# Stick-breaking attention in a two-block kernel: six pairs' lower parts move to GpSimd, and the first pair's scores and sums move into the value projection

**Profiler page.** The page is one execution under the profiler, slowest core; times in us unless marked ns, Lnnn a source line. Parts: engine busy times, 40 slices in busy tenths (PEclk is TensorE's granted clock), DMA queues, the critical chain, the costliest instruction groups (busy, mean ns, idle before and its releaser), DMA issues.

```text
span 2354.0 us, 31502 instructions
## 1 busy us (share of the span) xinstructions
PE 2319.3 (99%) x12981; PEld 1988.0 (84%) x12981; DVE 1065.6 (45%) x1543; ACT 907.5 (39%) x1347; POOL 1086.6 (46%) x812
## 2 busy tenths in 40 slices
PE   8999999999999999999999999999999999999997
PEld 6767888888888988778888888889999999999886
DVE  3147755622210614867465222117676446754403
ACT  4324643522222425945434222225344334322321
POOL 5423844444455452048335444554445444544452
PEclk9999999999999999999999999999999999999999
DMA  4211422223232242324123322333211222232332
GB/s 164 90 63 63 160 73 75 96 90 99 91 107 99 97 132 77 87 82 160 63 72 99 99 94 95 100 98 114 66 45 64 90 91 89 90 98 90 99 99 72
DMA packets 69055, 219.69 MB, mean 93 GB/s; under 512 B 9840, under 2 KB 14064, under 8 KB 68912
## 3 DMA queue, kind: packets, MB, share of 16 engines
q1 hardware_dynamic: 64160, 214.26, 28.2%
q10 hardware_dynamic: 4752, 3.42, 0.5%
HBM read 207.29 MB, written 2.10 MB: 89 GB/s over the span
## 4 chain that ended last, share of the span: by engine, by line
PE 92%; DVE 5%; ACT 2%; issue 1%; DMA 1%; SPq 0%; DVEq 0%; ACTq 0%
PE ps L439 74%; PE ps L558 6%; PE ps L935 2%; PE ps L973 1%; PE ps L719 1%; PE ps L743 1%; PE ps L633 1%; DVE x L1687 1%; PE ps L880 1%; PE ps L836 1%; DMA w_land<-in_units 1%; PE ps L852 1%; PE ps L857 1%; DVE acc L1766 1%; PE ps L463 1%
## 5 line engine op out<-in xcount | busy, mean ns | idle before, releaser
L2413 POOL TENSOR_TENSOR w_lo<-w_land,w_hi 128x512 fp32r<-128x512 f32 x768 | 1045.7, 1389 | 1151.8 <-ACT w_hi L1070 1151.2
L439 PE MATMUL ps<-u_hi,w_hi 128*128 128x512 f32 (+3 forms) x2360 | 754.8, 346 | 13.1 <-DVE u_lo L1666 12.7
L439 PE MATMUL ps<-u_lo,w_hi 128*128 128x512 f32 (+3 forms) x2360 | 751.0, 344 | 0.0
L439 PE MATMUL ps<-u_hi,w_lo 128*128 128x512 f32 (+3 forms) x2360 | 748.4, 343 | 0.0
L1070 ACT ACTIVATE w_hi<-w_land 128x1024 fp32r<-128x1024 f32 x384 | 400.8, 1050 | 249.2 <-DMA w_land<-in_units 246.4
L439 PEld LDWEIGHTS ps<-u_hi,w_hi 128*128 128x128 f32 x2360 | 420.3, 188 | 76.4 <-DVE u_lo L1666 15.1
L439 PEld LDWEIGHTS ps<-u_lo,w_hi 128*128 128x128 f32 x2360 | 417.8, 188 | 56.4 <-issue 1.2
L439 PEld LDWEIGHTS ps<-u_hi,w_lo 128*128 128x128 f32 x2360 | 418.4, 188 | 54.9
L439 PE MATMUL ps<-hid_hi,w_hi 128*128 128x512 f32 (+1 forms) x594 | 220.2, 371 | 0.0
L439 PE MATMUL ps<-hid_lo,w_hi 128*128 128x512 f32 (+1 forms) x594 | 219.7, 370 | 0.0
L439 PE MATMUL ps<-hid_hi,w_lo 128*128 128x512 f32 (+1 forms) x594 | 219.4, 369 | 0.0
(11 more groups left out here) (354 smaller groups left out, 3244.2 us busy)
## 6 DMA issues: line engine op xcount, KB each, us to landing
w_land<-in_units SPq DMA_DIRECT2D x384, 512.0 KB, 3.4
x<-in_xT SPq DMA_DIRECT2D x4, 528.0 KB, 7.0
arena<-in_memT ACTq DMA_DIRECT2D x2, 1024.0 KB, 6.1
outT<-x SPq DMA_DIRECT2D x16, 128.0 KB, 1.7
sb_split<-sb_split SPq DMA_DIRECT2D x14, 128.0 KB, 2.5
sb_q_lo<-sb_q_lo SPq DMA_DIRECT2D x13, 128.0 KB, 2.3
sb_split<-sb_q_lo SPq DMA_DIRECT2D x8, 128.0 KB, 3.0
sb_k_lo<-sb_split SPq DMA_DIRECT2D x6, 128.0 KB, 3.1
```

The source lines that it names most:

```text
L439: ins = pe.matmul(ps[:, bank, at:at + c1 - c0], w, rhs(k, c0, c1)[which], start=first and h == 0, stop=last and h == 2)
L2413: pool.tensor_tensor(w_lo[:, u % LAND, half], w_land[:, u % LAND, half], w_hi[:, u % RING, half].bitcast(F32), ALU.subtract).then_inc(*uni ...
```

**Old kernel.**

- median of 3 runs: 2352.88 us
- profiled execution: 2355.29 us, span 2354.0 us
- mean granted clock: 0.997 of full speed
- PE busy: 2319.3 us (99%)
- DVE, ACT, POOL busy: 1065.6 us (45%), 907.5 us (39%), 1086.6 us (46%)
- stick-breaking from the second pass of `sb_v` to the last `times_v`: 899 to 1026 us of the span

**Computes.**

```
z = einsum('bhtd,bhsd->bhts', qb, kb) * scale
log_1m = where(strict, log_sigmoid(-z), 0.0)
suffix = cumsum(log_1m, reverse) - log_1m
a = where(strict, exp(log_sigmoid(z) + suffix), 0.0)
o = einsum('bhts,bhsd->bhtd', a, vb)
return o @ w_out
```

**Change tried.**

- **Split.** On DVE `upper_pair(i)` makes only the two upper copies of pairs 2 to 7 and raises a new semaphore, `sb_upper`. POOL's new `lower_pair(i)` waits for it and does the two subtractions, raising `sb_split` for SP and PE. POOL does the six pairs in order, behind the units of `sb_v` and ahead of the units of `sb_out`.
- **Place of the copies.** Pair 2's copies stand ahead of softplus(1, 1) as before; pair 3's move from there to behind softplus(1, 1). Pairs 4 to 7 stand where they were.
- **First pair.** z(0, 1), sums(1, 0) and z(1, 1) move from behind the third pass of `sb_v` to behind its second, third and fourth steps. ACT's work on them moves ahead of its read of the last token block, and DVE's softplus(0, 1) ahead of its own.

```diff
-                by_token("sb_v", u_tok, 4, [((3, 1), first_scores), ((7, 1), second_scores)],
+                by_token("sb_v", u_tok, 4, [((3, 1), first_scores), ((7, 1), second_scores), ((9, 1), lambda: z(0, 1)),
+                                            ((10, 1), lambda: sums(1, 0)), ((11, 1), lambda: z(1, 1))],
...
-                for i in range(SB_H // 2):
+                for i in range(1, SB_H // 2):
...
+                next_softplus(1)
+                weights(1, 0, 0)
+                weights(1, 0, 1)
                 tokens("sb_v", 3, 1, sb_v)
...
                 softplus(1, 0)
+                softplus(0, 1)
                 tokens("sb_v", 2, 1, sb_v)
...
+                    if i >= 6:
+                        dve.wait_ge(*sb_split.at(SPLITS_BEFORE[i - 2]))
...
+                    dve.tensor_copy(q_hi, sb_qT[:, i, :]).then_inc(*sb_upper.up())
+                    dve.tensor_copy(k_hi, sb_kT[:, i, :]).then_inc(*sb_upper.up())
...
+                upper_pair(2)
+                for i in range(1, SB_H // 2):
+                    softplus(1, i)
+                    if i == 1:
+                        upper_pair(3)
                     if i + 1 < SB_H // 2:
                         softplus(0, i + 1)
-                    if i:
-                        out_lo(i - 1)
-                    for j in ((2, 3), (4,), (5,), (6,), (7,))[i] if i < 5 else ():
-                        split_pair(j)
+                    out_lo(i - 1)
+                    if i < 5:
+                        upper_pair(i + 3)
...
+            def lower_pair(i):
+                q_hi, k_hi = (u_hi[:, 4, XS], u_lo[:, 4, XS]) if i == UNSTACKED else STACKED[i][0:2]
+                k_lo = k_tile(i) if i == UNSTACKED else KEYS_LO[i]
+                pool.wait_ge(*sb_upper.at(2 * (i - 2) + 1))
+                pool.tensor_tensor(q_tile(i), sb_qT[:, i, :], q_hi.bitcast(F32), ALU.subtract).then_inc(*sb_split.up())
+                pool.wait_ge(*sb_upper.at(2 * (i - 2) + 2))
+                pool.tensor_tensor(k_lo, sb_kT[:, i, :], k_hi.bitcast(F32), ALU.subtract).then_inc(*sb_split.up())
...
             last_squares(2, "sb_q")
+            lo_to(UNIT["sb_out"])
+            for i in range(2, SB_H // 2):
+                lower_pair(i)
             memory_sums(1, "sb_out")
```

More of the change, by code:

```diff
@@ L364, in build @@
         hid_at, silu_at, hid_hi_at, hid_lo_at, conv_at = (sem(n) for n in ("hid", "gate_act", "hid_hi", "hid_lo", "gate_conv"))
+        sb_upper = sem("sb_upper")
         sb_split, sb_stacked, sb_c, sb_ab, sb_lo_at, sb_a0, sb_a = (
@@ L894, in second_scores @@
                     z(1, 0)
-                by_token("sb_v", u_tok, 4, [((3, 1), first_scores), ((7, 1), second_scores)],
+                by_token("sb_v", u_tok, 4, [((3, 1), first_scores), ((7, 1), second_scores), ((9, 1), lambda: z(0, 1)),
+                                            ((10, 1), lambda: sums(1, 0)), ((11, 1), lambda: z(1, 1))],
                          lambda g, b: (4, 5, 6, 7, 3, 4, 6, 7)[4 * g + b], [(0, range(4)), (1, (0, 1)), (1, (2, 3))])
-                for i in range(SB_H // 2):
+                for i in range(1, SB_H // 2):
                     more = i + 1 < SB_H // 2
-                    if i:
-                        sums(0, i)
+                    sums(0, i)
                     if more:
@@ L905, in stick_breaking @@
                         await_empty([6, 7])
-                    if i:
-                        times_v(i - 1)
+                    times_v(i - 1)
                     if not more:
@@ L1495, in stick_breaking, with next_softplus @@
                 hi_to(UNIT["sb_v"] + 7 + LEAD + 1)
-                tokens("sb_v", 3, 1, sb_v)
[L1497 to L1507, removed]
-                    if i + 1 < SB_H // 2:
[L1509 to L1514, removed]
+                def next_softplus(i):
+                    absolute(0, i, 0)
+                    exponential(0, i, 0)
+                    absolute(0, i, 1)
+                    log1p(0, i, 0)
+                    exponential(0, i, 1)
+                    log1p(0, i, 1)
+                next_softplus(1)
+                weights(1, 0, 0)
+                weights(1, 0, 1)
+                tokens("sb_v", 3, 1, sb_v)
+                for i in range(1, SB_H // 2):
+                    absolute(1, i, 0)
+                    exponential(1, i, 0)
+                    absolute(1, i, 1)
+                    log1p(1, i, 0)
+                    weights(0, i, 0)
+                    exponential(1, i, 1)
+                    weights(0, i, 1)
+                    log1p(1, i, 1)
+                    if i + 1 < SB_H // 2:
+                        next_softplus(i + 1)
                     weights(1, i, 0)
                     weights(1, i, 1)
-                    if i:
-                        out_hi(i - 1)
+                    out_hi(i - 1)
                 out_hi(SB_H // 2 - 1)
@@ L2156, in stick_breaking, with upper_pair @@
                 softplus(1, 0)
+                softplus(0, 1)
                 tokens("sb_v", 2, 1, sb_v)
-                def split_pair(i):
+                def upper_pair(i):
                     free = {4: 0, 5: 1, 6: 1, 7: 3}.get(i)
@@ L2175, in stick_breaking @@
                     dve.wait_ge(*ready_at["sb_v", 1, b])
-                for i in range(SB_H // 2):
-                    if i:
-                        softplus(1, i)
+                upper_pair(2)
+                for i in range(1, SB_H // 2):
+                    softplus(1, i)
+                    if i == 1:
+                        upper_pair(3)
                     if i + 1 < SB_H // 2:
                         softplus(0, i + 1)
-                    if i:
-                        out_lo(i - 1)
-                    for j in ((2, 3), (4,), (5,), (6,), (7,))[i] if i < 5 else ():
-                        split_pair(j)
+                    out_lo(i - 1)
+                    if i < 5:
+                        upper_pair(i + 3)
                 out_lo(SB_H // 2 - 1)
```

**Estimate beforehand.** PE was taken as the bound, in a ring with ACT. -1.0 us to pair 2, turned into +0.7 at pair 3, and +2.3 from pair 5 on gave +3.0: 2355.9 us from a median of 2352.88, range 2351.4 to 2359.6.

**Effect.** Run time stayed within half a per cent, up by 0.20%.

| | before | after |
|---|---|---|
| median, 16 runs each, side by side | 2354.03 us (2352.22 to 2358.04) | 2359.17 us (2356.17 to 2361.17) |
| ratio | | 1.0020, 95% interval 1.0013 to 1.0027 |
| median in a second comparison (27 and 11 runs) | 2355.68 us | 2358.76 us, ratio 1.0013 (1.0004 to 1.0021) |
| profiled execution | 2355.29 us | 2360.45 us, span 2359.1 us |

The kernel became slower: by 5.1 us of the median in the first comparison and by 3.1 us in the second; 3.0 us were forecast. Both intervals lie above 1, so the loss is clear of the noise. By the medians the first lies a little past the 0.2% (4.7 us) within which the forecast called it no change, the second inside.

What follows compares the result with a forecast made beforehand.

Steps and rivals of the forecast that it cites:

- PE is the bound, and taking subtractions off DVE gives nothing by itself: Loop over pairs: a ring of PE and ACT; reordering can give at most 3.5 us of PE's waits for ACT.
- The first pair inside the third pass: At z(1, 1): the 1.48 us wait for ACT goes and PE is 1.7 us ahead.
- Pair 2, split by POOL: At z(0, 2): POOL, not ACT, releases it near 932.2 us; PE keeps 1.0 of the 1.7 us.
- Pair 3: At z(0, 3): late copies and POOL's split delay the stacking; it starts 0.7 us later than before, bounds -1.0 to +3.3.
- z(0, 3) waits 1 to 2 us: Sign to look for at pair 3 in the new trace; no wait there would mean the forecast is wrong.
- The halves of sb_out behind pair 7: From pair 5 on: POOL's eight halves slow DVE's copies and subtractions in two softplus, +2.3 us, bounds 0 to +4.2.
- The sum: Whole kernel: -1.0 to pair 2, turned into +0.7 at pair 3, and +2.3 from pair 5 on make +3.0 us.
- Can't be told from none: Whole kernel: a difference under 0.2% (4.7 us) can't be told from none, so the forecast reads as no change.
- The rival in which POOL's block decides: Pairs 5 and 6: DVE becomes the bound; sum +5.2 to +7.5 us, 2358 to 2360.4 us; chance 0.20.
- rival of DVE as the bound: Loop: twelve subtractions, 8.3 us, come off the path; faster by over 4.7 us, about 2346 us; chance 0.04.

Runs made afterwards that it cites:

- k1: Kernel after with sb_out's halves in their old place, pair 3's copies early and pair 2's lower parts on DVE: 2352.80 us, 0.9993 of before.
- e2b: The kernel of e2 timed again in a later comparison: 2352.94 us, 0.9989 of before.
- e2: Kernel after with only the first pair's spread kept; DVE makes all splits, pairs 2 and 3 ahead of softplus(1, 1): 2353.76 us, 0.9995 of before.
- f1: Kernel after with pair 3's upper copies directly behind pair 2's and sb_out's halves back in their old place: 2352.85 us, 0.9996 of before.
- h1: Kernel after with only pair 3's upper copies moved directly behind pair 2's; sb_out's halves stay late: 2355.18 us, 1.0002 of before.
- r2_after_timed: Kernel after, unchanged, timed and profiled again (its third profile): median 2358.76 us, 1.0013 of before.
- r_after: Kernel after, unchanged, profiled once more (its second profile): 2359.61 us.
- e1: Kernel after with the eight sb_out weight halves back ahead of the pairs' lower parts on POOL: 2356.09 us, 1.0003 of before.
- e4: Kernel after without the first pair's spread; POOL's lower parts, pair 3's late copies and sb_out's late halves stay: 2360.57 us, 1.0021 of before.
- e3: Kernel after with four unused matmuls filling PE's wait before z(0, 2), one fewer in a later stage: 2358.88 us, 1.0013 of before.

**Why the prediction was right or wrong.**

- **PE is the bound, and taking subtractions off DVE gives nothing by itself**: right. k1 and e2b show it: the same -1.8 us with and without them.
- **The first pair inside the third pass** (the wait of 1.48 us goes, PE is 1.7 us ahead): right. z(1, 1) has no wait after, and e2 keeps 1.8 us of it.
- **Pair 2, split by POOL** (z(0, 2) waits for POOL, PE keeps 1.0): right; it kept 1.21 to 1.44 us in the three profiles of the kernel after, and e2 shows -1.77 where DVE splits.
- **Pair 3** (SP starts near 938.7, z(0, 3) 0.7 us late): the mechanism is right, its size depends on the execution. SP's first copy was at 939.73, less the 1.08 us by which this execution was late 938.65. z(0, 3) was at +0.71 in the third profile, with 2.45 us from the issue of the last copy to z; in the second profile it took 3.98 us (946.57 to 950.55), and +2.25. I took the median of the earlier trace rows for a transfer whose lateness PE pays in full. In the first profile the step did not decide: the halved clock had already made PE late, and z(0, 3) found its parts there, ready for 1.4 us; by these transfers alone it would have been at about +0.6, close to the forecast. f1, h1 and k1 confirm the stacking as the cause of the wait: with the copies early it is gone.
- **The clock** stands in no step. "z(0, 3) waits 1 to 2 us" failed for that in the first profile: it did not wait at all, which the prediction had named as a sign of being wrong, and was 1.94 us late. Assumed was unbroken work of 13.83 us behind z(0, 2); it took 17.02.
- **The halves of sb_out behind pair 7** (+2.3 us, PE waits at sums(1, 5) and sums(0, 6)): right in place and mechanism: +2.4 us in all three profiles, with waits of 2.3 us. That the size fits so well is in part luck, since two terms were off and nearly cancel. Seven of the eight copies and subtractions paid, as forecast, but 5.4 us together and not 7.2 (in the rows above, against 0.42 and 0.69 us for 512 columns and 0.56 and 0.96 for 768). And what swallowed it before PE noticed was 3.0 us, where 4.9 were taken (3.1 + 0.9 + 0.9). The GPSIMD Engine Reference of the Trainium skill (section 1, Specifications) names VectorE instructions in a two-port mode or with two SBUF inputs as those that contend with GpSimd. The rows of DVE above agree for the subtraction, with two SBUF inputs (1.66 us), and for the value, with one input in PSUM (0.68 us). The copy pays too (1.51 us); whether it ran in a two-port mode no run here shows.
- **The sum.** The 1.2 us of gain turned into a loss of 0.71 to 2.25 at pair 3; up to 1.6 came behind it where the clock fell after a long wait, and 2.4 from the block. That gives the +3.16 to +6.29 of the three profiles, and the forecast's +3.0 is the lower end: it is what the third profile shows, step by step, when the transfers are on time and the clock holds. "Can't be told from none" was too cautious: with these numbers of runs the intervals are some 0.07 to 0.09% to either side. Of the 3.3 us between the 2355.9 forecast and the 2359.17 measured, 1.15 are the starting point: the median of the kernel before is 2354.03 over 16 runs, and 2352.88 over three. The rival in which POOL's block decides came near the total of the first comparison (+5.1, against its +5.2 to +7.5), but not by its sum: the block cost 2.4 us, not 4.2, and the rest came at pair 3 and with the clock. In the rival of DVE as the bound the figure is off: 8.3 us less than 2352.88 is 2344.6, not about 2346; nothing else hangs on it.

**What to carry to other kernels.**

Work moved to an idle engine is not free if its results have readers with little slack, or if the same engine's older work is pushed behind it: here a block of weight halves that nobody wanted soon came to stand beside the two softplus that paid for it. Before you take work off an engine, ask whether that engine sets the period; the two windows with and without the splits had the answer. And where a step ends in transfers, forecast with their slow end too, because the reader pays that end while the fast end is hidden.

**What the runs showed of the hardware that was not expected.**

The granted clock fell to half from about 935 to 942 us in three profiles, and stayed at 1.00 in others of the same order of work. PE had waited 0.92 us (after), 1.13 (f1) and 0.91 us (h1) for POOL and then run z(0, 2), whose matmuls use 64 rows; with 0.96 us in r2_after_timed, 0.74 in r_after, 0.85 in e1 and 0.78 in e4 the same sequence kept its clock, and with the wait filled (e3) or cut to 0.40 us or less (k1, e2, e2b) it kept it too. The wait was there whenever it fell at this place, but it does not decide alone; what does stays open. Behind the longer waits at z(0, 3) the clock fell to 0.66 of full speed, as the mean of 950 to 955 us, in two profiles (3.53 us in r_after and 2.93 in e4) and held in a third (3.03 us in e3). The time of the last transfer of pair 3, from its issue to z(0, 3), varied from 2.45 us (e1, r2_after_timed) to 3.98 us (r_after) for the same copy; what delays it was not tried.
